# Stage borders of the third block: gate sections spread further, first pieces and output tiles started by row blocks, a first section beside the last norm

**Profile.** The page is one execution under the profiler, slowest core; times in us unless marked ns, Lnnn a source line. Parts: engine busy times, 40 slices in busy tenths (PEclk is TensorE's granted clock), DMA queues, the critical chain, the costliest instruction groups (busy, mean ns, idle before and its releaser), DMA issues. The chain is left out here.

```text
span 4228.7 us, 46582 instructions
## 1 busy us (share of the span) xinstructions
PE 3846.2 (91%) x19656; PEld 2874.5 (68%) x19656; DVE 1742.6 (41%) x2984; ACT 1016.2 (24%) x1902; POOL 533.0 (13%) x492
## 2 busy tenths in 40 slices
PE   6998898888989888799998999999889998899898
PEld 3586555486655443366497888898887886696678
DVE  1003447742277879831043333333554335212421
ACT  3002222222232421122022122212333232231331
POOL 0000000001000001000101111102231112221451
PEclk9999999997989999856999999999999999999999
DMA  6101000022100001000022111111111111111242
GB/s 215 40 30 50 21 11 1 1 90 98 30 21 16 13 25 38 25 1 10 21 80 80 51 40 50 41 50 50 52 33 53 48 43 44 46 41 51 84 144 91
DMA packets 190576, 203.76 MB, mean 48 GB/s; under 512 B 9744, under 2 KB 161440, under 8 KB 190240
## 3 DMA queue, kind: packets, MB, share of 16 engines
q1 hardware_dynamic: 183456, 188.20, 14.2%
q10 hardware_dynamic: 6912, 12.59, 0.8%
HBM read 175.60 MB, written 25.17 MB: 47 GB/s over the span
## 5 line engine op out<-in xcount | busy, mean ns | idle before, releaser
L348 PE MATMUL pg<-t 128*128 128x256 f32 (+6 forms) x8742 | 2127.3, 401 | 117.0 <-POOL t L2506 18.8
L348 PEld LDWEIGHTS pg<-t 128*128 128x128 f32 (+2 forms) x8742 | 1402.1, 196 | 664.6 <-issue 465.4
L348 PE MATMUL pg<-t,t 128*128 128x256 f32 (+2 forms) x5392 | 912.7, 325 | 37.8 <-DVE t L2751 13.1
L348 PEld LDWEIGHTS pg<-t,t 128*128 128x128 f32 (+1 forms) x5392 | 775.0, 192 | 124.9 <-issue 45.3
L360 PE MATMUL pg<-t 128*128 128x128 f32 x1220 | 215.0, 317 | 172.1 <-DVE t L1958 20.6
L360 PEld LDWEIGHTS pg<-t 128*128 128x128 f32 x1220 | 168.4, 165 | 262.9 <-issue 107.1
L348 PEld LDWEIGHTS po<-t 128*128 128x128 f32 (+3 forms) x1554 | 223.3, 216 | 85.3 <-issue 59.2
L348 PE MATMUL pss<-t 64*128 64x256 f32 (+10 forms) x1248 | 251.1, 443 | 22.7 <-DMA t<-in_w_ada_dram 21.5
L510 POOL TENSOR_TENSOR t<-t,t 128x1024 fp32r<-128x1024 f32 (+1 forms) x80 | 186.8, 2347 | 600.7 <-ACT t L502 600.7
L348 PE MATMUL po<-t,t 128*128 128x512 f32 (+2 forms) x1296 | 261.1, 354 | 0.9 <-ACT t L2660 0.9
L669 POOL TENSOR_SCALAR t<-t 128x1 f32<-128x1 f32 (+3 forms) x107 | 35.3, 330 | 1736.0 <-ACT t L638 878.0
(11 more groups left out here) (360 smaller groups left out, 2489.8 us busy)
## 6 DMA issues: line engine op xcount, KB each, us to landing
t<-in_w_in_dram SPq DMA_DIRECT2D x36, 1024.0 KB, 5.4
t<-in_w_ff_dram SPq DMA_DIRECT2D x32, 1024.0 KB, 5.2
t<-in_w_in_dram SPq DMA_DIRECT2D x58, 512.0 KB, 4.1
t<-in_w_ada_dram SPq DMA_DIRECT2D x12, 1024.0 KB, 5.2
gates_between<-t ACTq DMA_DIRECT2D x48, 256.0 KB, 2.0
t<-gates_between SPq DMA_DIRECT2D x48, 256.0 KB, 2.7
t<-in_x_dram SPq DMA_DIRECT2D x16, 512.0 KB, 9.2
t<-in_w_out_dram SPq DMA_DIRECT2D x8, 1024.0 KB, 8.9
```

Of the source, the lines that this page charges most:

```text
L348: ins = T.e.matmul(out, a, b, start=start and i == 0, stop=stop and i == n - 1, skip_group_check=True)
```

**Old kernel.**

| what | value |
|---|---|
| median of 3 runs | 4230.45 us |
| the profiled execution, its span | 4230.0 us, 4228.7 us |
| TensorE busy | 3846.2 us (91%) |
| VectorE, ScalarE, GpSimd busy | 1742.6, 1016.2, 533.0 us |
| 3840 to 3982 us (gated attention): TensorE busy, granted clock | 119.56 of 142 us, 0.92 |
| 3982 to 4092 us (branch products) | 110.00 of 110 us, 0.98 |
| 4092 to 4131 us (last products, before the output product) | 26.17 of 39 us, 0.90 |
| 4131 to 4228 us (output product) | 93.98 of 97 us, 0.97 |

**Task.**

```python
def hybrid_layer(x, ...):
    h = rms_norm_3(x, norm_g)                 # behind the second block's final rms_norm
    proj = h @ w_in                           # ..., ag (output gates), ..., mg (3 x 1024 branch gates)
    y_a = sliding_window_attention(q, k, v, attn_sinks) * silu(ag)
    o_b = gated_linear_attention(gq, gk, gv, log_alpha)
    y_b = rms_norm_3(o_b, gla_out_norm) * silu(gg)
    y_c = gated_group_rms_norm(ssd_scan(...) + xh * ssd_D, sz, ssd_out_norm)
    branches = stack([y_a, y_b, y_c])         # 512 wide each
    u = einsum("bsnw,nwd->bsnd", branches, w_branch)
    merged = sum(sigmoid(mg) * u, over n)
    return x + merged @ w_out
```

**Patch.** The gates of the gated attention go at 5.1 steps a call (6.0 before), and its last tile has two more calls between its products and its turn. The high parts and rests of branch C are made in two halves, the first after four of the eight gate sections, the second behind the eighth. The first four pieces of the branch products take rows 0 and 1 of four first, then rows 2 and 3. The first four row tiles of the output product take rows 0 to 5 of eight ahead of the wait for the last sums. The first four row tiles of `ag0` are computed one by one in the closing rounds of the last norm. VectorE writes the product of branch C into the sum directly, where GpSimd copied it.

```diff
-    def finish(self, part, *args):
+    def finish(self, part, *args, beside=None):
         for i in range(self.n, self.n + self.steps - 1):
             self.round(i, part, *args)
+            if beside:
+                beside(i - self.n)
...
-    s.N.finish(pe_norm, p, T)
+    p.early = Early(p, "first half of the output gates")
+    s.N.finish(pe_norm, p, T, beside=lambda t: pe_early(p, s.N, t, T))
...
+def pe_early(p, N, t, T):
+    e = p.early
+    T.wait_ge(*e.u.before)
+    T.wait_ge(*p.s_wlow.at(e.w.count))
+    T.wait_ge(*N.U[t, 1].free)
+    ins = rows_times_chunk(p, T, e.u.x[:, t * 256:t * 256 + 256], e.w, (tiled(p.hh), tiled(p.hl)), t)
+    if t == 3:
+        ins.then_inc(*T.fill(e.u))
+        p.half_done()
...
-GATES = (0, 8, 16, 24)
-Q1, Q2, Q3 = 1.4, 2.0, 6.0
+GATES = (range(8), range(8, 16), range(16, 24))
+Q1, Q2, Q3 = 1.4, 2.0, 5.1
...
-        run(both(act_gla(p, s.g, s, one["A"]), act_gates(p, s, two["A"], 2), Q3))
-        run(both(pool_gla(p, s.g, s, one["G"]), chain(pool_gates(p, two["G"], 2), pool_rest_of_c(s, two["G"])), Q3))
+        run(both(act_gla(p, s.g, s, one["A"]), gates_and_parts(p, B, two["A"]), Q3))
+        run(both(pool_gla(p, s.g, s, one["G"]), chain(pool_gates(p, two["G"], GATES[2][:4]),
+                                                          pool_first_rest(B, two["G"], range(2)),
+                                                          pool_gates(p, two["G"], GATES[2][4:]),
+                                                          pool_first_rest(B, two["G"], range(2, 4))), Q3))
...
+    return chain(act_gates(p, B, A, GATES[2][:4]), act_high_parts(B, A, 2, range(2)),
+                 act_gates(p, B, A, GATES[2][4:]), act_high_parts(B, A, 2, range(2, 4)), act_high_parts(B, A, 0, range(4)))
...
+        if i == 0:
+            T.wait_ge(*p.s_wlow.at(w.count))
+            for j in range(4):
+                B.U[j] = p.g.next()
+                T.wait_ge(*B.U[j].before)
+                rows(j, w, range(B.kt // 2))
...
+        rows(i, w, range(B.kt // 2 if i < 4 else 0, B.kt)).then_inc(*T.fill(B.U[i]))
...
+        v.tensor_tensor(b if i in B.added else B.of(B.m, i), b, u.x[:, :], ALU.mult).then_inc(*V.free(u))
...
-        if br == 2:
-            G.e.tensor_copy(m, b).then_inc(*G.give(f.s_sum))
...
+    if ch == 0:
+        T.wait_ge(*B.s_mparts.at(10))
+        for t in range(4):
+            o.U[ch, t] = p.g.next()
+            T.wait_ge(*o.U[ch, t].before)
+            rows(t, range(6))
...
-    run(pe_split_N(p, w, T, "ag0", win[:, 768:1024], 256, s.th))
+    for t in range(4, NT):
+        u = w.U["ag0", t] = p.g.next()
+        T.wait_ge(*u.before)
+        T.all_of(s.th)
+        rows_times_chunk(p, T, u.x[:, 0:256], p.early.w, p.h, t).then_inc(*T.fill(u))
+    p.close(p.early.w, u.full)
...
         uo.close()
         ub.close()
         yield
+        yield from rest(2 * (t == NT - 1))
         u = g.U["turn", t] = p.g.next()
```

More of the change, by code:

```diff
@@ L244, in use_slots @@
     def use_slots(self):
+        for L in self.lanes[0].values():
+            L.chunks.closes = L.chunks.split = 0
         self.raw = self.rounded(self.wbuf[0], [128, 4, 1024], 0, F32)
@@ L252, in use_slots, with leave_slots @@
         self.s_whigh, self.s_wlow = self.sig("weight_high"), self.sig("weight_low")
+    def leave_slots(self):
+        self.wlast = [max((self.slast[q + j][0] for j in range(2)), key=lambda c: c.closed) for q in (0, 2, 0, 2)]
+        self.wat = 0
     def new_chunk(self, src, kt, cols):
@@ L361, in turn, with tiled @@
     return ins
+def tiled(x):
+    return x.rearrange("p k (t c) -> p k t c", c=128)
 def split(x, c):
@@ L452, in pe_split_T @@
             for k in range(KT):
-                ins = three(T, u.x[0:n, :], (w.block(p.high, k, 0, n), w.block(p.low, k, 0, n)),
-                            (half(h[0], k, q), half(h[1], k, q)), k == 0, k == KT - 1)
+                ins = three(T, split(u.x[0:n, :], 128), (w.block(p.high, k, 0, n), w.block(p.low, k, 0, n)),
+                            [x[:, k, q * 4:q * 4 + 4, :] for x in h], k == 0, k == KT - 1)
                 if k < KT - 1:
@@ L474, in pe_split_N @@
         for k in range(KT):
-            ins = three(T, u.x[:, 0:cols], (h[0][:, k, ts], h[1][:, k, ts]), (w.row(p.high, k), w.row(p.low, k)),
+            ins = three(T, u.x[:, 0:cols], [x[:, k, t, :] for x in h], (w.row(p.high, k), w.row(p.low, k)),
                         k == 0, k == KT - 1)
@@ L626, in dve_norm @@
             u = N.U[t, h]
-            high, low = [d[:, h * 4:h * 4 + 4, t * 128:t * 128 + 128] for d in N.dest]
+            high, low = [d[:, h * 4:h * 4 + 4, t, :] for d in N.dest]
+            if N.spilled:
+                V.wait_ge(*N.spilled[t])
             V.wait_ge(*N.s_high.at(2 * t + h + 1))
@@ L671, in pool_root, with __init__, gate, parts @@
     return G.e.tensor_tensor(out, out, p.half[:, 0:out.shape[1]], ALU.pow)
+class Branches:
+    def __init__(self, p, order, kt, cols, gate_src, weight_src, outs):
+        self.order, self.kt, self.cols, self.gate_src, self.weight_src, self.outs = order, kt, cols, gate_src, weight_src, outs
+        self.U = {}
+        self.t_out = [p.expect(f"gate_out_{i % len(outs)}") for i in range(48)]
+        self.s_high, self.s_rest, self.s_parts = p.sig("branch_high"), p.sig("first_branch_rest"), p.sig("branch_parts")
+        self.pieces = [(ch, br, h, c) for ch in range(D // cols) for br in order for h in range(2)
+                       for c in range(cols // 128)]
+    def gate(self, g):
+        return self.gate_src(self.order[g // 8], g % 8)
+    def parts(self, y, low, high):
+        self.y, self.low, self.high = y, low, high
+    def sum(self, p, m, bufs):
+        self.m, self.bufs = m, bufs
+        self.begin, self.first = p.ends(), len(p.chunks) - len(p.announced)
+        self.t_in = [p.expect(f"gate_in_{i % len(bufs)}") for i in range(48)]
+        self.s_gate, self.s_sum = p.sig("gate"), p.sig("branch_added")
+        self.added, n = {}, 0
+        for i, piece in enumerate(self.pieces):
+            if piece[1] != self.order[0]:
+                n += 1
+                self.added[i] = n
+    def sum_split(self, p, mlow, mhigh):
+        self.mlow, self.mhigh = mlow, mhigh
+        self.s_mhigh, self.s_mparts = p.sig("sum_high"), p.sig("sum_parts")
+        self.whole = [i for i, piece in enumerate(self.pieces) if piece[1] == self.order[2]]
+    def of(self, x, i):
+        ch, _, h, c = self.pieces[i]
+        return half(x, ch * (self.cols // 128) + c, h)
+    def last_col(self, i):
+        return self.pieces[i][3] == self.cols // 128 - 1
@@ new lines, in announce_gates, with pe_gates, rest_of_gates, act_gates @@
+def announce_gates(p, B, gates):
+    for g in gates:
+        p.announce(B.gate(g), KT, 128)
+def pe_gates(p, B, T, gates, ready):
+    for g in gates:
+        yield from pe_split_T(p, B, T, ("gate", g), B.gate(g), 128, ready)
+def rest_of_gates(gates):
+    yield from rest(len(gates) * 2 * KT)
+def act_gates(p, B, A, gates):
+    for g in gates:
+        def empty(c, h, u):
+            i, n = 2 * g + h, len(B.outs)
+            A.wait_ge(*u.full)
+            if i >= n:
+                A.wait_ge(*B.t_out[i - n])
+            A.e.activation(B.outs[i % n], u.x[:, :], ACT.Copy).then_inc(*A.free(u))
+            A.own()
+            A.e.dma_start(p.gd[i], B.outs[i % n]).then_inc(B.t_out[i][0], 16)
+        yield from on_split_T(p, B, ("gate", g), 128, A, empty, act_splits)
@@ new lines, in act_high_parts, with pool_gates, pool_first_rest @@
+def act_high_parts(B, A, br, rows):
+    for k in rows:
+        A.e.activation(B.high[br][k], B.y[br][k], ACT.Copy).then_inc(*A.give(B.s_high))
+    yield
+def pool_gates(p, G, gates):
+    for g in gates:
+        for h in range(2):
+            yield from rest(KT - 1)
+            closed(p, G, pool_splits)
+            yield
+def pool_first_rest(B, G, rows):
+    br = B.order[0]
+    for k in rows:
+        G.wait_ge(*B.s_high.at(k + 1))
+        G.e.tensor_tensor(B.low[br][k], B.y[br][k], B.high[br][k].bitcast(F32), ALU.subtract).then_inc(*G.give(B.s_rest))
+    yield
@@ new lines, in pe_products, with rows @@
+def pe_products(p, B, T):
+    def rows(i, w, ks):
+        ch, br, h, c = B.pieces[i]
+        n, hs, u = B.order.index(br), slice(h * 512, h * 512 + 512), B.U[i]
+        for k in ks:
+            T.wait_ge(*(B.s_parts.at((n - 1) * B.kt + k + 1) if n else B.s_rest.at(k + 1)))
+            ins = three(T, u.x[:, :], (w.block(p.high, k, c), w.block(p.low, k, c)),
+                        (B.high[br][k][:, hs], B.low[br][k][:, hs]), k == 0, k == B.kt - 1)
+        return ins
+    for i, (ch, br, h, c) in enumerate(B.pieces):
+        if (h, c) == (0, 0):
+            w = p.chunk(B.weight_src(br, ch), B.kt, B.cols)
+        if i == 0:
[4 more added lines that the diff above has]
+                rows(j, w, range(B.kt // 2))
+        elif i >= 4:
+            B.U[i] = p.g.next()
+            T.wait_ge(*B.U[i].before)
```

(262 more changed lines are left out.)

49 lines of the change are left out of this document (26 added, 23 removed).

**Estimate beforehand.** TensorE sets the third block's pace, so idle time closed at three borders comes off the end: -18 to -20, -9 and -5, with +2 allowed against a small gain, summed to near -34, giving 4197 us, range 4186 to 4210.

**After the run.** Run time went down by 0.87%.

The changed kernel takes 4193.58 us (median of 4 runs, 4192.74 to 4194.6), the kernel before 4230.4 us beside it: a ratio of 0.9913 (95% interval 0.9896 to 0.993), 36.8 us less: faster by 0.9%, and the interval lies wholly under 1. The forecast was 4197 us, 4186 to 4210.

The account below looks back on a forecast made before the run.

Parts of the forecast that it names:

- -18 to -20 us for the attention: Gated attention: last tile's 14.4 us wait and small early waits go, about 3 us of slow starts too; -18 to -20.
- -9 for the norm: Last norm: four early row tiles of the gate section, 2.8 us each, fill four waits of 10.6 us; about -9.
- -5 for the output product: Output tiles waited 13.1 us; only two of four fit in, since banks come free after late gates and multiplies; -5.
- +2 for first pieces that start late: Branch products: first pieces directly follow the gates, so branch parts and reloaded gates come later; +2 allowed.
- the -34: The prediction's stated sum over the three borders: near -34 us.
- a gain from halved rows: First branch pieces: a small gain, without a size, set against the +2 allowance.
- 20 gate steps, 14 us: Gated attention's last tile: about 20 steps of 0.70 us between its products and its turn remove the 14.4 us wait.
- The subtraction in front: Gated attention's last tile: GpSimd's 2.35 us subtraction stood ahead of the root, within the 14.4 us wait.
- its loss in the middle: Gated attention: the two subtractions moved to the middle cost one tile perhaps 4 us.
- slow starts: Gated attention: 24 matmuls behind the long wait took 7.85 us against 5.6 steady; about 3 us of such loss goes.
- The way to slower: Gated attention: seven turns stand bare some 4 us, first pieces wait 8 us for branch parts; 4238 us, slower 0.03.

**Why the prediction was right.**

**The main cause.** TensorE stood idle at three stage borders and lost a second time behind each wait, when its first matmuls ran slowly; the change put work there that was due anyway. The gated attention with the branch products gave 18.6 of the 36.8 us: with the old ratio of gate steps back and the two extra calls taken out, everything else as changed, that stretch took 13.6 us more and the kernel 4204.98 us instead of 4193.58. The last norm gave 11.6 us, the output product 4.8 (by the stretches of the two traces). The forecast came near because each border was priced by its own waits, not by TensorE's 91%.

**The sum: right in its three large terms, not as it was added.** The terms were -18 to -20 us for the attention, -9 for the norm, -5 for the output product and +2 for first pieces that start late. They add to -30 to -32, which is 4198 to 4200 us; the -34 and the 4197 leave the +2 out, or set it against a gain from halved rows that got no size. Measured it was -18.6, -11.6 and -4.8, with the first pieces in the first of them. That the forecast was only 3.4 us off is in part luck: the +2 did not come, and the norm gave 2.6 us more than was counted.

**The gated attention: right in size, not in the reason given for it.** The prediction wanted 20 gate steps, 14 us, to cover the 14.4 us wait of the last tile. That wait was not of such length by itself. With nothing in its way, the chain from the tile's products to the last of VectorE's three multiplies is 5.6 us (3936.6 to 3942.2 in the changed kernel). Before, it was 15.9 us: GpSimd's root came 4.1 us late, behind a 2.35 us subtraction that had itself to wait for ScalarE, and three more subtractions ran beside the multiplies, which took 8.3 us in sum instead of 2.1. So 10 steps cover the chain: with the new ratio kept and only the two extra calls taken out, the last turn waited for nothing and the stretch took 271.6 us for 271.8. The prediction named the subtraction in front; that the others slowed VectorE fourfold stood in the trace, and it did not use it. The Trainium skill's "GPSIMD Engine Reference" (Specifications) says that GpSimd shares its SBUF interfaces with VectorE, with contention for VectorE instructions that have two SBUF inputs; by that rule the trace agrees, 2.71 to 2.83 us for 0.69.

**What the spreading buys.** With the old ratio and GpSimd's last two subtractions moved behind the last tile, the last turn waited 4.1 us instead of 10.5 and the stretch took 280.4 us; with them in front 285.4; with the spreading 271.8, and 290.4 before the change. Of the 18.6 us, 5.0 come without the spreading, 5.0 more could have come from GpSimd's order too, and 8.6 came only with the new ratio: at 5.1 steps a call the weight splits of the early tiles fall behind the root in GpSimd's order, and their waits, 8.1 us, go. The forecast counted 5.4 of these, since a turn of 2.7 us stood in a row that it did not add; against that, its loss in the middle, "perhaps 4 us", was 5.7. Together 22.5 us of idle time became 8.2, and busy time fell by 4.3 us, where 3 were forecast for slow starts.

**The first pieces: no loss.** The allowance of +2 us for branch parts that come late was too careful. In the changed kernel the first pieces wait 0.7 us for a rest and 0.2 us for a bank. By the trace, the products with rows 0 and 1 run while GpSimd makes the last rests; no run was made without that order.

**The last norm: mis-sized, -9 for -11.6.** The waits were counted, the slow starts were not: idle time fell by 7.7 us (12.6 to 4.9) and busy time by 4.0 (41.1 to 37.2). Behind each 2.6 us wait the eight turns of a tile took 1.97 us instead of 1.09, and the first 72 matmuls of the section 10.45 instead of 8.70; the granted clock of the stretch rose from 0.81 to 0.96 of full speed, so less of it was at the lower of the two levels, 1.2 for 2.4 GHz. The Trainium skill, "TensorE: Matmul & The Clock Gate" (What's actually happening), describes a clock that is set by how busy TensorE has been of late and is the lower one when it is idle; the trace agrees, with 0.81 where the waits stood and 0.96 where they were filled. Computing the early row tiles behind the norm's rounds instead of inside them cost 12.7 us in the stretch, where TensorE's waits grew by 7.9. Against the gain stood a wait that was not foreseen: TensorE reached the next section before ScalarE had emptied the banks, 2.1 us where it had been 0.5.

**The output product: -5 for -4.8, and for the reason given.** The prediction held that the output tiles would be kept back by the banks of the last four branch pieces, whose gates are loaded late, and not by the sums. It took the late loads as given; the queue shows why they are late. The load of a weight chunk, which waits for the last piece, stands ahead of the four gates. With that load moved behind them the wait of 8.3 us vanished and the kernel took 4179.82 us. The gates, whose buffers were free, went out at 4088.43, behind the weights at 4087.38. The Trainium skill, "DMA: Bandwidth & Descriptors" (Anatomy of one DMA — SWDGE (gpsimd) path), says that DMA engines do not wait on semaphores and that the issuing sequencer does it before dispatch; its section is on GpSimd's path, and the trace agrees for these loads, which SyncE issues.

**The way to slower** (turns standing bare at seven tiles, since each has 15 gate steps instead of 18) did not come: two calls' steps, 7.1 us, cover a chain of 5.6 us. Only the tile with the two subtractions ahead of its root waited. Its price was also added wrongly: 4 us at seven tiles and 8 us for the first pieces are 36 us, which on 4197 is 4233 and not 4238.

**What stays open.** The 5.0 us of the attention's stretch that come without the spreading are not divided among the halved parts of branch C, the first pieces in row halves, the copies taken from GpSimd, and a further edit: the pieces of a chunk now go by half of the positions first and by columns second. Nor was the early start of the output tiles undone by itself. Parts that no edit touches start up to 6.5 us earlier or later in another build; the times are read beside the stretches for that reason.

**What to carry to other kernels.**

Before filling a wait, measure the chain behind it without what disturbs it: here 14.4 us of wait hid a chain of 5.6, and the filler needed was half of what the wait asked for. Price an idle border by its wait and by the slow matmuls behind it, and look at what a queue holds back by program order: one load that waits for the last product kept four small ones, and with them the next stage, for 8 us. In a mixture of a filler and a chain, the phase decides: here a weight split of the filler cost the chain nothing where it fell behind the root in GpSimd's order, and 1.3 to 4.1 us where it fell in front.

**What the runs showed of the hardware that was not expected.**

- A VectorE product of two SBUF operands (128x512, float32) takes 0.69 us alone and 2.71 to 2.83 us beside GpSimd subtractions. With one operand in PSUM it takes 0.68 to 0.69 us beside such a subtraction too (the changed kernel, from 4076.66 on).
- Behind waits of only 2.6 us, one after another, the eight turns of a tile took 1.97 us for 1.09, and the 72 matmuls that followed, after a further wait of 1.5 us, 10.45 us for 8.70.
- The same instructions ahead of the changed parts started up to 6.5 us earlier in another build.
